# A third of the modulation moves from the stage of queries and keys to the stage of the long filters

## The chip, the cores and the metric

The kernel runs on one core of one Trainium2 chip. The metric is the device time of one execution in microseconds; the runs shown are three of the same program. Names of engines: TensorE (PE, its weight loads PEld), VectorE (DVE), ScalarE (ACT), GpSimd (POOL), and SyncE (SP), which here only issues transfers.

## The reference

Three blocks follow one another on 1024 tokens of width 1024, all in fp32. The second is a conditioned block: a vector `c` (and a second one for the context) is passed through silu and multiplied with `w_mod`, [1024, 6 x 1024], and `b_mod` is added. The result is cut into six: shift, scale and gain of the mixer and shift, scale and gain of the experts.

```python
mx = (sc @ w_mod[l] + b_mod[l])[:, None, :]
sh1, sc1, g1, sh2, sc2, g2 = jnp.split(mx, 6, axis=-1)
hx = modulate(rms_norm(x, norm1_g[l]), sh1, sc1)
yx = mixer_sublayer(hx, kc, vc, rope, ...)     # attention, long filters, fourier
x = x + g1 * yx
h2 = modulate(rms_norm(x, norm2_g[l]), sh2, sc2)
x = x + g2 * expert_choice_moe(h2, ...)
```

Only `sh1` and `sc1` are wanted before the mixer; `g1` is wanted at the mixer's end and the other three at the experts. The mixer has grouped attention (queries and keys normalised per head and turned by position), a branch with long filters that a small network makes from the position, and a branch with a Fourier transform. The network of the filters has two layers of width 64 with a sine after each; its result is multiplied with a decay and divided by the sum of its sizes.

## The kernel before

The program is a row of stages, each with lists of instructions for every engine written out by hand; an engine works through its list in order, waits on semaphores, and all engines meet at the end of a stage.

The modulation is 12 steps of 512 columns of `w_mod`. `MOD_STEPS` says how many of them each of three stages makes: 4 in the stage of the memory attention in the first block (`memory_conv_phase`), 4 in `query_key_phase`, 4 in `hyena_filter_phase`. In each the work is the same: SP loads weights; TensorE multiplies silu (two columns, for `c` and the context) with them in 8 chunks of 128 rows (`modulation_rows`; each call appears as two matmuls in the trace); the two rows of the product are copied from PSUM to SBUF; `turn_rows` turns them, 128 columns at a time, to columns (again two matmuls each in the trace); the bias is added.

`query_key_phase` ("qk" in the trace) works on five row blocks of 1024 tokens in ten units of 512. Per unit: ScalarE squares, TensorE sums the squares of a head (L2509), ScalarE takes logarithm (L2477) and exponential (L2481), VectorE multiplies with the gain (L2548) and with the cosine table (L2551), TensorE rotates (L2503), VectorE multiplies with the sine table (L2528) and adds (L2531), SP stores a finished block (L2455). TensorE makes `part(j, 0)` of the modulation after the sums of unit j and `part(j, 1)` after the rotation of unit j - 1. VectorE's first product waits for both tables; SP issues the first 2 MB of weights (`load_w(0)`) ahead of the tables, the others between the row blocks.

`hyena_filter_phase` ("filter") makes its steps in pieces of 256 columns, 1 MB of weights each, in two buffers `mod_w`: the load of piece n waits until piece n - 2 is used. Pieces 0 to 2 stand between the layers of the network. Then come eight rounds, one for each 128 positions: TensorE's taps (L2789), the sum of sizes of the round before (L2780), and one piece of the modulation; VectorE multiplies with the decay (L2838) and forms sum and difference; ScalarE takes sizes (L2910) and copies a row of the modulation (L2894). The product of a piece goes to one of two PSUM buffers, so piece n waits for the copy of piece n - 2's rows (`rows_made`). Beside this six lines of the short convolution go through: ScalarE the first tap (L2885), VectorE two more (L2813), SP loads and stores lines between the other transfers. In rounds 1, 3, 5 and 6 the first tap of lines 2 to 5 stands in ScalarE's list ahead of the sizes. After the rounds come the turn of all the rows (L2026), VectorE's reciprocal of the sum (L2857), the transposes of the gain (L2801) and the addition of the bias (L2863).

Of the kernel before, what the change touches and what calls it, by code (L numbers as in the profile page):

```python
# [12 lines left out]
ACT = mybir.ActivationFunctionType  # L13
AX = mybir.AxisListType
P = 128
T = 1024
HALF = 512
# [1993 lines left out]
            sp.wait_ge(loaded, 16 * len(pairs))  # L2011


MOD_STEPS = (4, 4, 4)


def modulation_rows(nc, acc, w, silu, cs):
# [379 lines left out]
def query_key_phase(nc, name, ident, block_ones, rot, src_rows, q_gain, k_gain, cos_d, sin_d, dst_rows, copies, w_mod, silu, bias, cols, first, n_steps):  # L2397
# [8 lines left out]
    with Phase(nc, name) as ph:  # L2406
# [5 lines left out]
        sums, moved = ([ph.ps(f"{n}{s}", [P, HALF]) for s in range(2)] for n in ("sums", "moved"))  # L2412
        rows = [ph.sb(f"rows{s}", [2, HALF]) for s in range(2)]
        made = [ph.ps(f"made{s}", [2, HALF]) for s in range(2)]
        made_cols = ph.ps("made_cols", [P, 4 * n_steps, 2])
        x_loaded, w_loaded = [ph.sem(f"x_loaded{n}") for n in range(NQ)], [ph.sem(f"w_loaded{s}") for s in range(RING)]
        gains_loaded, tables_loaded, copied, stored = ph.sem("gains_loaded"), ph.sem("tables_loaded"), ph.sem("copied"), ph.sem("stored")
        eps_ready, square_ready, sums_ready, log_ready, inv_ready = (ph.sem("eps_ready"), ph.sem("square_ready"), ph.sem("sums_ready"),
# [9 lines left out]
        @block.sync  # L2428
        def _(sp):
            def load_w(n):  # L2430
                if n >= RING:
                    sp.wait_ge(made_ready, n - RING + 1)
                sp.dma_start(w[n % RING][:, :, :], w_view[:, :, (first + n) * HALF:(first + n + 1) * HALF]).then_inc(w_loaded[n % RING], 16)

            def load_x(n):
                sp.dma_start(x[n][:, :], src_rows[n]).then_inc(x_loaded[n], 16)

            load_x(0)
            for g, v in enumerate((q_gain, k_gain)):
                for b in range(2):  # L2440
                    sp.dma_start(gains[64 * b:64 * b + 64, g:g + 1], v.rearrange("(p o) -> p o", o=1)).then_inc(gains_loaded, 16)
            load_w(0)
            sp.dma_start(cos[:, :], cos_d).then_inc(tables_loaded, 16)
            sp.dma_start(sin[:, :], sin_d).then_inc(tables_loaded, 16)
            for n in range(1, NQ):
                load_x(n)
                if n in (1, 3):
                    load_w(1 + n // 2)
            for dst, src in copies:
                sp.dma_start(dst, src).then_inc(copied, 16)  # L2450
            for n in range(3, n_steps):
                load_w(n)
            for n in range(NQ):
                sp.wait_ge(out_ready, 2 * n + 2)
                sp.dma_start(dst_rows[n], out[n][:, :]).then_inc(stored, 16)  # L2455
            sp.wait_ge(copied, 16 * len(copies))
            sp.wait_ge(stored, 16 * NQ)
# [65 lines left out]
        def _(dve):  # L2523
# [18 lines left out]
            for j in range(NU):  # L2542
                n, g = j // 2, (j // 2) // (NQ - 1)
# [14 lines left out]
            for n in range(n_steps):  # L2558
                if last_unit[n] == NU - 1:
                    copy_rows(n)  # L2560
            dve.wait_ge(turned_ready, n_steps)
            c0 = 4 * first
            tt(cols[:, c0:c0 + 4 * n_steps, :], made_cols[:, :, :],
# [79 lines left out]
def hyena_filter_phase(nc, name, ident, ones, featsT, w1, b1, w2, b2, w3, freq, decay, bias, rows, taps_w, taps_b, short, tables, table_hi,  # L2643
# [5 lines left out]
    NT, NC, NJ = T // P, rows.shape[0] // P, 8  # L2649
# [2 lines left out]
    chunks = [(1 - i // 4, i % 4) for i in range(NT)]  # L2652
    n_steps, w_view = MOD_STEPS[2], w_mod.rearrange("(c p) n -> p c n", p=P)
    conv_at = {1: 2, 3: 3, 5: 4, 6: 5}
    with Phase(nc, name) as ph:
        feats, w1_sb, w2_sb = ph.sb("feats", [E, T]), ph.sb("w1", [E, F]), ph.sb("w2", [F, F])
        w3_sb = ph.sb("w3", [F, 2 * W])
# [9 lines left out]
        acc = [ph.sb(f"acc{s}", [P, T]) for s in range(2)]  # L2667
        total = ph.sb("total", [P, W])
        mod_w = [ph.sb(f"mod_w{s}", [P, KD, HALF // 2]) for s in range(2)]
        mod_rows = ph.sb("mod_rows", [2, n_steps * HALF])  # L2670
        made = ph.ps("made", [2, 2 * P])
        mod_loaded, mod_used, cols_made = [ph.sem(f"mod_loaded{s}") for s in range(2)], ph.sem("mod_used"), ph.sem("cols_made")
        rows_made, rows_turned = ph.sem("rows_made"), ph.sem("rows_turned")
# [17 lines left out]
        def _(sp):  # L2691
# [51 lines left out]
                load_line(c + 2)  # L2743
            for i in range(2, NT):
                load_decay(i)
                if i + 3 < 2 * n_steps:
                    load_mod(i + 3)
                if i == 4:
                    store_line(2)
                    load_line(4)  # L2750
                if i == 6:
                    store_line(3)
                    load_line(5)
# [6 lines left out]
        def _(pe):  # L2760
# [23 lines left out]
            for i in range(NT):  # L2784
                e, u = chunks[i]
                if i >= 2:
                    pe.wait_ge(filt_ready, i - 1)
                for d in range(2):
                    mm = nc.tensor.matmul(taps_ps[i % 2][:, d, :], hidden[1][:, e + 2 * u * P:2 * (u + 1) * P:2], w3_sb[:, d * W:(d + 1) * W],  # L2789
                                          start=True, stop=True)  # L2790
                mm.then_inc(taps_ready, 1)
                if i >= 1:
                    sizes(i - 1)
                if i + 3 < 2 * n_steps:
                    modulation(i + 3)
            sizes(NT - 1)
            pe.wait_ge(rows_made, 2 * n_steps)
            turn_rows(nc, pre[1][:, 0:8 * n_steps].rearrange("p (b r) -> p b r", r=2), mod_rows, ident).then_inc(rows_turned, 1)
            pe.wait_ge(gain_ready, 1)
            for c in range(2):  # L2800
                tr = nc.tensor.transpose(pre[0][:, c * P:(c + 1) * P], gain[:, 256 + c * P:256 + (c + 1) * P], ident[:, :])  # L2801
# [67 lines left out]
        def _(act):  # L2869
# [21 lines left out]

            def mod_row(n):
                act.wait_ge(mod_used, n + 1)
                nc.scalar.activation(mod_rows[:, n * 2 * P:(n + 1) * 2 * P], made_in(n), ACT.Copy).then_inc(rows_made, 1)  # L2894

            first_tap(0)
            for j in range(4):
# [6 lines left out]
            for i in range(NT):  # L2904
# [3 lines left out]
                if i >= 2:  # L2908
                    act.wait_ge(summed, i - 1)
                nc.scalar.activation(size[i % 2][:, :, :], filt[i % 2][:, :, :], ACT.Abs).then_inc(size_ready, 1)  # L2910
                if i + 2 < 2 * n_steps:
                    mod_row(i + 2)
                if i + 4 < NJ:
                    high(i + 4)

        @block.gpsimd
        def _(pool):
# [3093 lines left out]
```

## Time and profile before

| | us |
|---|---|
| median of the runs shown | 4493.28 (4487.31 to 4496.62) |
| profiled execution | 4482.44 |
| its span | 4480.7 |
| TensorE busy | 3889.7 (87% of the span) |
| VectorE busy | 2656.0 (59%) |
| ScalarE busy | 1940.2 (43%) |
| GpSimd busy | 427.6 (10%) |
| stage of queries and keys, first issue to first issue of the next stage | 1290.09 to 1364.81 |
| stage of the long filters, likewise | 1691.81 to 1796.22 |

Times in the rows count from the span's start. Busy shares are means over some thirty stages with different limits; what a stage costs is read from its own rows. A matmul in fp32 appears with its length as modelled, so the distance between starts says more than the length of one.

### The profile page before, as it was taken

Reading aid. Unit: us, or ns where it says so; the run is one execution under the profiler, and the core shown is the slowest. Engines: PE = TensorE matmul, PEld = TensorE weight load, DVE = VectorE, ACT = ScalarE, POOL = GpSimd, SP = SyncE. Lnnn points to the kernel's source line nnn. Section 1 sums busy time; section 2 is a strip of 40 time slices with the busy share of each in tenths; the row PEclk is TensorE's granted clock in tenths of the full one; section 3 lists DMA queues with packets and bytes.
Section 4 is the critical chain, followed back from the end, with each engine's and each line's share of the span. In section 5 each row is a group of like instructions: output and inputs, shape, how many; then the busy total and the mean of one; then the engine's idle time right before and its main releaser. Section 6 shows DMA issues by size and latency. Waiting matters only on the chain. (4 is left out here: it accounts for less than half of the span.)

```text
span 4480.7 us, 52055 instructions
## 1 busy us (share of the span) xinstructions
PE 3889.7 (87%) x18983; PEld 3101.7 (69%) x18983; DVE 2656.0 (59%) x3156; ACT 1940.2 (43%) x2632; POOL 427.6 (10%) x327
## 2 busy tenths in 40 slices
PE   8996977799987897979839999999998898774979
PEld 6885835588845773867528888888886686553867
DVE  4335945511126775656368999999997524546552
ACT  3013732311124662224317777777775301553533
POOL 0000032320001211110000101101100400000020
PEclk9998988899998998989959999999998899896989
DMA  4324242132241006146239999999997233524441
GB/s 141 110 84 124 51 156 59 50 102 95 94 165 49 22 13 234 48 168 188 88 126 406 391 393 379 381 395 378 383 391 270 71 103 96 190 65 140 106 141 38
DMA packets 443009, 770.79 MB, mean 172 GB/s; under 512 B 107335, under 2 KB 269703, under 8 KB 441704
## 3 DMA queue, kind: packets, MB, share of 16 engines
q1 hardware_dynamic: 413880, 693.53, 44.2%
q10 hardware_dynamic: 24368, 58.47, 3.4%
q0 software_dynamic: 4608, 16.78, 1.4%
q8 instruction: 93, 1.52, 0.1%
q14 instruction: 60, 0.49, 0.0%
HBM read 647.31 MB, written 118.88 MB: 171 GB/s over the span
## 5 line engine op out<-in xcount | busy, mean ns | idle before, releaser
L71 PE MATMUL b_in_acc<-b_in_acts_hi,b_in_w_hi 128*128 128x512 f32 (+1 forms) x1456 | 572.9, 393 | 47.7 <-POOL b_in_w_lo L1168 20.5
L72 PE MATMUL b_in_acc<-b_in_acts_lo,b_in_w_hi 128*128 128x512 f32 (+1 forms) x1456 | 570.2, 392 | 0.0
L73 PE MATMUL b_in_acc<-b_in_acts_hi,b_in_w_lo 128*128 128x512 f32 (+1 forms) x1456 | 570.1, 392 | 0.0
L4227 DVE TENSOR_TENSOR experts_w_lo<-top_xT,experts_w_hi 128x2048 fp32r<-128x2048 f32 x192 | 437.3, 2290 | 62.1 <-ACT experts_w_hi L4172 62.1
L4227 DVE TENSOR_TENSOR experts_w_lo<-experts_ring,experts_w_hi 128x2048 fp32r<-128x2048 f32 x192 | 435.8, 2288 | 31.8 <-ACT experts_w_hi L4172 29.6
L66 DVE CAST b_in_w_hi<-b_in_w 128x1024 fp32r<-128x1024 f32 (+1 forms) x91 | 65.4, 719 | 638.4 <-PE b_in_acc L73 627.4
L4172 ACT ACTIVATE experts_w_hi<-top_xT 128x2048 fp32r<-128x2048 f32 x192 | 367.7, 1919 | 126.3 <-PE experts_gate L73 72.5
L4172 ACT ACTIVATE experts_w_hi<-experts_ring 128x2048 fp32r<-128x2048 f32 x192 | 367.8, 1921 | 115.3 <-PE experts_up L73 64.8
L71 PEld LDWEIGHTS b_in_acc<-b_in_acts_hi,b_in_w_hi 128*128 128x128 f32 (+1 forms) x1456 | 275.0, 189 | 111.3 <-POOL b_in_w_lo L1168 21.1
L73 PEld LDWEIGHTS b_in_acc<-b_in_acts_hi,b_in_w_lo 128*128 128x128 f32 (+1 forms) x1456 | 274.7, 189 | 59.1
L72 PEld LDWEIGHTS b_in_acc<-b_in_acts_lo,b_in_w_hi 128*128 128x128 f32 (+1 forms) x1456 | 275.0, 189 | 58.3 <-issue 0.5
L71 PE MATMUL experts_gate<-experts_w_hi,experts_xg_hi 128*128 128x512 f32 x512 | 202.2, 395 | 4.8 <-DVE experts_w_lo L4227 4.8
L71 PE MATMUL experts_y_ps<-experts_w_hi,experts_act_hi 128*128 128x512 f32 x512 | 205.3, 401 | 0.0
L71 PE MATMUL experts_up<-experts_w_hi,experts_xg_hi 128*128 128x512 f32 x512 | 200.8, 392 | 1.8 <-DVE experts_w_lo L4227 1.8
L73 PE MATMUL experts_gate<-experts_w_hi,experts_xg_lo 128*128 128x512 f32 x512 | 200.5, 392 | 0.0
L73 PE MATMUL experts_y_ps<-experts_w_hi,experts_act_lo 128*128 128x512 f32 x512 | 200.3, 391 | 0.0
L72 PE MATMUL experts_gate<-experts_w_lo,experts_xg_hi 128*128 128x512 f32 x512 | 200.2, 391 | 0.0
L760 ACT ACTIVATE b_in_out<-b_in_acc 128x512 f32<-128x512 f32 x76 | 45.5, 599 | 356.0 <-PE b_in_acc L73 355.4
L72 PE MATMUL experts_y_ps<-experts_w_lo,experts_act_hi 128*128 128x512 f32 x512 | 199.6, 390 | 0.0
L73 PE MATMUL experts_up<-experts_w_hi,experts_xg_lo 128*128 128x512 f32 x512 | 199.4, 389 | 0.0
L72 PE MATMUL experts_up<-experts_w_lo,experts_xg_hi 128*128 128x512 f32 x512 | 199.3, 389 | 0.0
L989 ACT ACT_TABLE_LOAD x8 | 10.3, 1283 | 303.3 <-DVE b_in_out L1104 293.7
(742 smaller groups left out, 8606.0 us busy)
## 6 DMA issues: line engine op xcount, KB each, us to landing
experts_ring<-in_w_gate SPq DMA_DIRECT2D x128, 1024.0 KB, 7.5
top_xT<-in_w_up SPq DMA_DIRECT2D x128, 1024.0 KB, 9.9
experts_ring<-in_w_down SPq DMA_DIRECT2D x64, 1024.0 KB, 9.5
top_xT<-in_w_down SPq DMA_DIRECT2D x64, 1024.0 KB, 9.3
b_in_w<-in_w_in SPq DMA_DIRECT2D x90, 512.0 KB, 3.9
proj<-b_in_out ACTq DMA_DIRECT2D x82, 512.0 KB, 2.7
x_spill<-top_xT SPq DMA_DIRECT2D x3, 4096.0 KB, 14.1
merge_gate<-proj SPq DMA_DIRECT2D x48, 256.0 KB, 3.9
```

Source lines behind the costliest of these rows:

```text
L66: return nc.vector.tensor_copy(hi, x)
L71: nc.tensor.matmul(out, w_hi, x_hi, start=start, stop=False)
L72: nc.tensor.matmul(out, w_hi, x_lo, start=False, stop=False)
L73: return nc.tensor.matmul(out, w_lo, x_hi, start=False, stop=stop)
L760: nc.scalar.activation(out_sb[s][0:m, at(h)], acc[s][h][0:m, :], ACT.Copy).then_inc(copied[s], 1)
L989: nc.scalar.activation(sig[s][:, at(h)], out_sb[s][:, at(h)], ACT.Sigmoid).then_inc(gate_sig[s], 1)
L4172: nc.scalar.activation(w_hi[n % HIS][:, :, :], ring[n % RING], ACT.Copy).then_inc(hi_ready, 1)
L4227: nc.vector.tensor_tensor(w_lo[n % HIS][:, :, :], ring[n % RING], w_hi[n % HIS][:, :, :].bitcast(F32), ALU.subtract).then_inc(lo_ready, 1)
```

## The change

`MOD_STEPS` becomes (4, 0, 8). The stage of queries and keys makes no modulation: no weights are loaded, and VectorE's list ends with the last sum. The stage of the long filters makes 16 pieces instead of 8. The three ahead of the rounds stay. The other 13 are spread over the eight rounds by `due`: 3; 4, 5; 6; 7, 8; 9, 10; 11; 12, 13; 14, 15. SP issues the loads of a round's pieces after the decay of that round (piece 5 after that of round 2) and before the lines. The rows are kept in three parts, a tile of their own and two rows of two tiles that are no longer read (`hidden[0]`, `turns`); ScalarE copies the row of the piece before each piece that is due. The turn goes over 32 blocks instead of 16.

```diff
@@ -2011,7 +2011,7 @@
             sp.wait_ge(loaded, 16 * len(pairs))
 
 
-MOD_STEPS = (4, 4, 4)
+MOD_STEPS = (4, 0, 8)
 
 
 def modulation_rows(nc, acc, w, silu, cs):
@@ -2412,7 +2412,7 @@
         sums, moved = ([ph.ps(f"{n}{s}", [P, HALF]) for s in range(2)] for n in ("sums", "moved"))
         rows = [ph.sb(f"rows{s}", [2, HALF]) for s in range(2)]
         made = [ph.ps(f"made{s}", [2, HALF]) for s in range(2)]
-        made_cols = ph.ps("made_cols", [P, 4 * n_steps, 2])
+        made_cols = ph.ps("made_cols", [P, max(4 * n_steps, 1), 2])
         x_loaded, w_loaded = [ph.sem(f"x_loaded{n}") for n in range(NQ)], [ph.sem(f"w_loaded{s}") for s in range(RING)]
         gains_loaded, tables_loaded, copied, stored = ph.sem("gains_loaded"), ph.sem("tables_loaded"), ph.sem("copied"), ph.sem("stored")
         eps_ready, square_ready, sums_ready, log_ready, inv_ready = (ph.sem("eps_ready"), ph.sem("square_ready"), ph.sem("sums_ready"),
@@ -2439,12 +2439,13 @@
             for g, v in enumerate((q_gain, k_gain)):
                 for b in range(2):
                     sp.dma_start(gains[64 * b:64 * b + 64, g:g + 1], v.rearrange("(p o) -> p o", o=1)).then_inc(gains_loaded, 16)
-            load_w(0)
+            if n_steps:
+                load_w(0)
             sp.dma_start(cos[:, :], cos_d).then_inc(tables_loaded, 16)
             sp.dma_start(sin[:, :], sin_d).then_inc(tables_loaded, 16)
             for n in range(1, NQ):
                 load_x(n)
-                if n in (1, 3):
+                if n_steps and n in (1, 3):
                     load_w(1 + n // 2)
             for dst, src in copies:
                 sp.dma_start(dst, src).then_inc(copied, 16)
@@ -2558,6 +2559,8 @@
             for n in range(n_steps):
                 if last_unit[n] == NU - 1:
                     copy_rows(n)
+            if not n_steps:
+                return
             dve.wait_ge(turned_ready, n_steps)
             c0 = 4 * first
             tt(cols[:, c0:c0 + 4 * n_steps, :], made_cols[:, :, :],
@@ -2652,6 +2655,8 @@
     chunks = [(1 - i // 4, i % 4) for i in range(NT)]
     n_steps, w_view = MOD_STEPS[2], w_mod.rearrange("(c p) n -> p c n", p=P)
     conv_at = {1: 2, 3: 3, 5: 4, 6: 5}
+    left = 2 * n_steps - 3
+    due = [range(3 + left * i // NT, 3 + left * (i + 1) // NT) for i in range(NT)]
     with Phase(nc, name) as ph:
         feats, w1_sb, w2_sb = ph.sb("feats", [E, T]), ph.sb("w1", [E, F]), ph.sb("w2", [F, F])
         w3_sb = ph.sb("w3", [F, 2 * W])
@@ -2667,7 +2672,8 @@
         acc = [ph.sb(f"acc{s}", [P, T]) for s in range(2)]
         total = ph.sb("total", [P, W])
         mod_w = [ph.sb(f"mod_w{s}", [P, KD, HALF // 2]) for s in range(2)]
-        mod_rows = ph.sb("mod_rows", [2, n_steps * HALF])
+        row_parts = [ph.sb("mod_rows", [2, 2 * T])[:, :], hidden[0][0:2, :], turns[0:2, :]]
+        row_at = [(part, c0) for part in row_parts for c0 in range(0, part.shape[1], 2 * P)]
         made = ph.ps("made", [2, 2 * P])
         mod_loaded, mod_used, cols_made = [ph.sem(f"mod_loaded{s}") for s in range(2)], ph.sem("mod_used"), ph.sem("cols_made")
         rows_made, rows_turned = ph.sem("rows_made"), ph.sem("rows_turned")
@@ -2743,8 +2749,11 @@
                 load_line(c + 2)
             for i in range(2, NT):
                 load_decay(i)
-                if i + 3 < 2 * n_steps:
-                    load_mod(i + 3)
+                if i == 2 and due[1][-1] >= 5:
+                    load_mod(5)
+                for n in due[i]:
+                    if n >= 5:
+                        load_mod(n)
                 if i == 4:
                     store_line(2)
                     load_line(4)
@@ -2791,11 +2800,16 @@
                 mm.then_inc(taps_ready, 1)
                 if i >= 1:
                     sizes(i - 1)
-                if i + 3 < 2 * n_steps:
-                    modulation(i + 3)
+                for n in due[i]:
+                    modulation(n)
             sizes(NT - 1)
             pe.wait_ge(rows_made, 2 * n_steps)
-            turn_rows(nc, pre[1][:, 0:8 * n_steps].rearrange("p (b r) -> p b r", r=2), mod_rows, ident).then_inc(rows_turned, 1)
+            b0 = 0
+            for part in row_parts:
+                bn = part.shape[1] // P
+                tr = turn_rows(nc, pre[1][:, 2 * b0:2 * (b0 + bn)].rearrange("p (b r) -> p b r", r=2), part, ident)
+                b0 += bn
+            tr.then_inc(rows_turned, 1)
             pe.wait_ge(gain_ready, 1)
             for c in range(2):
                 tr = nc.tensor.transpose(pre[0][:, c * P:(c + 1) * P], gain[:, 256 + c * P:256 + (c + 1) * P], ident[:, :])
@@ -2891,7 +2905,8 @@
 
             def mod_row(n):
                 act.wait_ge(mod_used, n + 1)
-                nc.scalar.activation(mod_rows[:, n * 2 * P:(n + 1) * 2 * P], made_in(n), ACT.Copy).then_inc(rows_made, 1)
+                part, c0 = row_at[n]
+                nc.scalar.activation(part[:, c0:c0 + 2 * P], made_in(n), ACT.Copy).then_inc(rows_made, 1)
 
             first_tap(0)
             for j in range(4):
@@ -2908,10 +2923,11 @@
                 if i >= 2:
                     act.wait_ge(summed, i - 1)
                 nc.scalar.activation(size[i % 2][:, :, :], filt[i % 2][:, :, :], ACT.Abs).then_inc(size_ready, 1)
-                if i + 2 < 2 * n_steps:
-                    mod_row(i + 2)
+                for n in due[i]:
+                    mod_row(n - 1)
                 if i + 4 < NJ:
                     high(i + 4)
+            mod_row(2 * n_steps - 1)
 
         @block.gpsimd
         def _(pool):
```

## Rows read from the trace of the kernel before

**Rows 1.** Timeline, queries and keys, one unit: start us, length us, engine, line, operation, count.
```profile
1310.11 1.12 PE L2509 MATMUL qk_sums<-qk_square,top_squares 128*128 128x512 f32 x2
...
1312.65 0.75 DVE L2548 SCALAR_TENSOR_TENSOR qk_xn<-qk_x,qk_gains,qk_inv 128x512 f32<-128x512 f32 x1 [2.00 <-ACT qk_inv L2481]
...
1313.44 0.69 DVE L2551 TENSOR_TENSOR qk_cos_part<-qk_xn,qk_cos 128x512 f32<-128x512 f32 x1
...
1314.14 0.69 DVE L2528 TENSOR_TENSOR qk_sin_part<-qk_moved,qk_sin 128x512 f32<-128x512 f32 x1
1314.93 0.69 DVE L2531 TENSOR_TENSOR qk_out<-qk_cos_part,qk_sin_part 128x512 f32<-128x512 f32 x1
...
1314.98 1.13 PE L2509 MATMUL qk_sums<-qk_square,top_squares 128*128 128x512 f32 x2
```

**Rows 2.** Timeline, beginning of the same stage.
```profile
1292.94 0.59 SPq L2433 DMA_DIRECT2D qk_w<-in_w_mod  x1
...
1297.05 0.63 ACT L2481 ACTIVATE qk_inv<-qk_logs 128x512 f32<-128x512 f32 x1
...
1303.74 0.75 DVE L2548 SCALAR_TENSOR_TENSOR qk_xn<-qk_x,qk_gains,qk_inv 128x512 f32<-128x512 f32 x1 [13.51 <-DMA qk_sin<-in_grid_sin]
```

**Rows 3.** Timeline, end of the same stage and SP's first issue of the next.
```profile
1361.79 0.32 SPq L2455 DMA_DIRECT2D k<-qk_out  x1
...
1364.81 1.12 SPq L1510 DMA_DIRECT2D gqa_k_raw<-k  x2
```

**Rows 4.** Timeline, long filters, first products of four rounds on TensorE.
```profile
1740.00 1.99 PE L2789 MATMUL filter_taps<-filter_w,filter_hidden 64*128 64x512 f32 x4
...
1747.38 1.99 PE L2789 MATMUL filter_taps<-filter_w,filter_hidden 64*128 64x512 f32 x4
...
1769.52 1.99 PE L2789 MATMUL filter_taps<-filter_w,filter_hidden 64*128 64x512 f32 x4
...
1773.35 1.99 PE L2789 MATMUL filter_taps<-filter_w,filter_hidden 64*128 64x512 f32 x4
```

**Rows 5.** Timeline, end of the long filters.
```profile
1783.97 2.59 PE L2780 MATMUL filter_norm<-filter_size,top_squares 128*128 128x512 f32 x4 [2.88 <-ACT filter_size L2910]
...
1786.49 6.98 PE L2026 MATMUL filter_pre<-top_squares,filter_mod_rows 2*128 2x2 f32 x32
...
1787.87 3.34 DVE L2857 RECIPROCAL hy_gain<-filter_total 128x512 f32<-128x512 f32 x1
```

**Rows 6.** Timeline, queries and keys, a sum matmul near the end.
```profile
1351.77 2.07 PE L2509 MATMUL qk_sums<-qk_square,top_squares 128*128 128x512 f32 x2
```

**Rows 7.** DMA issues of 1738:1742, then of 1754:1758: KB each, median us to landing.
```profile
filter_mod_w<-in_w_mod SPq DMA_DIRECT2D x1, 1024.0 KB, 10.6
...
filter_mod_w<-in_w_mod SPq DMA_DIRECT2D x1, 1024.0 KB, 5.8
...
filter_line<-proj SPq DMA_DIRECT2D x1, 512.0 KB, 7.3
```

**Rows 8.** Timeline of SP, long filters: three issues.
```profile
1740.10 0.38 SPq L2710 DMA_DIRECT2D filter_mod_w<-in_w_mod  x1
...
1754.86 0.38 SPq L2710 DMA_DIRECT2D filter_mod_w<-in_w_mod  x1
...
1755.90 0.43 SPq L2693 DMA_DIRECT2D filter_line<-proj  x1
```

**Rows 9.** Timeline of ScalarE, long filters: first tap of a line, and a row copy.
```profile
1744.83 1.24 ACT L2885 ACTIVATE filter_acc<-filter_line,filter_bias,filter_taps 128x1024 f32<-128x1024 f32 x1 [4.64 <-DMA filter_line<-proj]
...
1746.92 0.36 ACT L2894 ACTIVATE filter_mod_rows<-filter_pre 2x256 f32<-2x256 f32 x1
```

**Rows 10.** Timeline, long filters: piece 2 on TensorE, ahead of the loop.
```profile
1728.06 6.54 PE L2020 MATMUL filter_made<-filter_mod_w,modulation_silu 128*2 128x256 f32 x16 [5.68 <-DMA filter_mod_w<-in_w_mod]
```

**Rows 11.** Stretch: length, busy us (count) of PE, PEld, DVE, ACT, POOL, granted clock, DMA share, GB/s.
```profile
1790.00:1793.40 3.40, 3.40 (x17) 3.38 (x16) 1.21 (x1) 0.00 (x0) 0.00 (x0) 0.50 0.00 0
```

**Rows 12.** Timeline, queries and keys: a turn of one block of rows.
```profile
1333.91 1.05 PE L2026 MATMUL qk_made_cols<-top_squares,qk_rows 2*128 2x2 f32 x8 [1.12 <-DVE qk_rows L2537]
```

## Prediction

> **What bounds the kernel now.** I read four views, in this order: the timeline of the stage of queries and keys; the timeline of the stage of the long filters with SP's own rows; the transfers of both; the granted clock of short stretches. The two stages follow one another with the grouped attention between them, and each ends before the next begins. So the change is worth what the first gets shorter less what the second gets longer.
>
> In the stage of queries and keys TensorE sets the pace: one unit (half a row block) takes 4.87 us from one sum matmul to the next, and inside it are the block's own two products and six or seven modulation matmuls [rows 1]. VectorE's four operations of a unit, 0.75 and three of 0.69, leave it idle for a third of that time. The beginning is set by transfers: VectorE's first product waits until 1303.74 for the sine table, which queues behind the first 2 MB of modulation weights, though its other operand is done at 1297.68 [rows 2]. The stage ends with the store of the last block: issued at 1361.79, next stage at 1364.81 [rows 3].
>
> In the stage of the long filters the rounds of the loop follow each other on TensorE without a gap: a round with one piece of the modulation takes 7.38 us, one without 3.83 [rows 4]. So a piece costs 3.55 us of the path. At the end stands a long run of tiny matmuls, in which the rows are turned to columns: 32 in 6.98 us, 0.218 each, and the transposes of the gain wait behind it on TensorE. The reciprocal that these need is ready at 1791.21, before the run ends at 1793.47 [rows 5].
>
> **The stage of queries and keys, after.** The 64 modulation matmuls, 8 MB of weights, four row copies, four turns and the last addition go. What is left of TensorE's unit is two products of 1.12 us; VectorE becomes the bound. Its order per unit is product, cosine, sine and sum of the block before: from [rows 1], 0.79 to the cosine, 0.70 to the sine, 0.79 to the sum, and 0.79 to the next product as the same kind of dependence, 3.07 together. The loop through the other engines (sum matmul to product 2.54 us, product 0.75, rotation 1.1, for two units) gives 2.2 a unit and doesn't bind.
>
> The start: the tables are issued some 0.6 us sooner and no longer behind 2 MB; VectorE can begin when the exponential ends, at about 1298.0 [rows 2]. Nine units of 3.07 bring the last product to 1325.6, its cosine, the two sines and sums end 4.5 us later, 1330.2 (0.79 + 0.70 + 0.79 + 0.75 + 0.79 + 0.69). With 3.05 us for store and next stage [rows 3] the next stage starts at 1333.2: 31.5 us gained, the most that can be had. Against it stands the clock. The sum matmuls take 2.07 us instead of 1.12 where the clock is at its lower level [rows 6], so a unit would be 4.1 us of TensorE: nine of these from the first rotation (1298.9) and the tail of 3.5 us give a next stage at 1339.8, a gain of 25. With its modulation gone TensorE would be busy 0.73 of the time (2.24 of 3.07), and it comes to the stage idle; I take low units for about a third of the stage, 3 us: **a gain of 28.5 us**, bounds 25 and 31.5.
>
> **The stage of the long filters, after.** Sixteen pieces instead of eight. The first taps to change are those of round 1, at 1740.00; until then everything stands as before. From there TensorE has seven rounds of 3.83, twelve pieces of 3.55 (due lists 4,5; 6; 7,8; 9,10; 11; 12,13; 14,15) and the last sums, 1.93: 26.8 + 42.6 + 1.9 = 71.3 us, if nothing waits. That would end at 1811.3; the same work ended at 1786.49 before, with 2.88 us of idle time and slower sums at its end that now have cover [rows 5].
>
> Waits come on top. Two weight buffers mean that the load of piece n is issued when piece n-2 is done. For most pieces one other piece and one round lie between, 7.38 us, and a load that meets no others lands in 5.8 [rows 7]: covered. Two places are not.
>
> Piece 5 moves from round 2 to round 1, right behind piece 4, which ends at 1747.4. Its load can't go sooner than now, at 1740.10 [rows 8], and took 10.6 us, behind the two lines and two stores that SP issues just before it [rows 7]: it lands at 1750.7. **3.3 us of wait.**
>
> Piece 13 needs the row copy of piece 11, by the ring of product buffers. ScalarE makes that copy in round 6 behind the first tap of line 5 and the sizes. The load of line 5 stands on SP behind those of pieces 12 and 13, and piece 13's waits for piece 11 to be used, which is the start of round 6. As now with piece 7 and line 4 (1754.86 and 1755.90, line landed 7.3 later [rows 7, 8]), the line lands 8.4 us after that, and from first tap to end of the row copy ScalarE takes 2.45 [rows 9]: 10.9. TensorE would be ready after 3.83 + 3.55 = 7.4. **3.5 us of wait**; none if the line comes in 5, 5.6 if it takes the 10.6 of piece 5's load.
>
> After such idle time the clock is low for a while: 5.68 us idle, and the next 16 matmuls took 6.54 us, 3.0 more than a piece of the rounds [rows 10]. I take 2 us for each of the two waits, since these are shorter, bounds 0 and 3: **4 us**.
>
> The turn has 64 matmuls. Before, it ran at the lower clock throughout, granted 0.50 of 2.4 GHz [rows 11]; in the first stage eight of them took 1.05 us, 0.13 each, at the upper [rows 12]. Now TensorE comes to it busy, at the upper level: 8.4 us if it stays there, 14.0 at the lower. Since 7 us of such matmuls didn't raise the clock before, I take it to fall in the run: 11, which is **4.0 more** than the 6.98 of before.
>
> Sum: 1740.0 + 71.3 + 3.3 + 3.5 + 4.0 + 11.0 = 1833.1 against 1793.5, **39.6 us longer**. Bounds: 29.5 (no wait for the line, no clock, turn at 8.4) and 46.7 (line late, both pieces low, turn at 14).
>
> Other edits cost nothing on the path: eight more row copies of 0.36 us lie on ScalarE inside rounds of 7 to 11 us; the decays moved behind weight loads on SP are issued a round before VectorE wants them; the addition at the end, twice as wide, adds nothing that counts.
>
> **Rule against row.** In [rows 10] an idle 5.68 us was followed by almost a whole piece at the lower level. The Trainium skill, page "TensorE: Matmul & The Clock Gate", section "HAM oscillation — how this bites in real kernels", says of bursts of matmuls parted by waits for transfers that the clock falls in each wait and each burst starts cold. The trace agrees with it in that row. By the rule both pieces behind waits would cost the full 3.0, 2.0 more than in my sum: +13.1 net, 4506.
>
> **Net.** 39.6 - 28.5 = +11.1 us. The profiled execution took 4482.44, so 4493.5 by its own time; the median of the runs shown lies 10.84 higher, 4493.28, and gives **4504.4**. About 0.2%, 9 us, is what a measurement of this kernel can tell from no change.
>
> **Rivals.**
> The clock holds: TensorE, now denser in one stage, never falls after the waits (-4.0), turns at 8.4 (-2.6), and the first stage loses nothing to it (-3.0): +1.5 us, 4495, not slower. For it: [rows 4] and the equal rounds between its first and last show no slowed piece. Against: [rows 6, 10, 11]. It decides from about 2 us of the 9.6.
>
> Line 5 is in time, as its transfer is half a megabyte in a queue that holds little else: no second wait and no cold piece, -5.5: +5.6, 4499, no difference that can be told. For: the later lines need not all take 7.3. Against: the same order of load, store, line gave 7.3.
>
> The ring starves: loads take the 10.6 us of piece 5's, each of the pieces 8 to 11 and 13 to 15 waits 10.6 - 7.4 = 3.2, some 22 us more: 4526. For: the one load already in company took that long. Against: two stores and two lines stand right in front of that one only, and piece 7's took 5.8 [rows 7]; later ones meet at most a line, a store and a decay.
>
> That it comes out faster by over 9 us needs less than 31.5 - 9 = 22.5 us in the filters, where eight pieces alone are 28.4 and only 3.5 of idle time is won back; I see no way to it.
>
> **How the numbers follow.** Forecast 0.56, with bounds of -2 (29.5 less 31.5) and +22 (46.7 less 25); clock holds 0.20; line in time 0.14; starved 0.10. Of the forecast's own cases three in four lie above 9 us, 0.42; with the starved case and a little of the third that makes slower 0.54. Same takes the clock case, most of the line's and the rest of the forecast's, 0.44; faster 0.02. The range runs from the bounds' low end, 4491, to 4516, and leaves out the starved case and the far tails.
>
> **What will show it.** In the first stage: VectorE back to back from about 1298, units of 3.1 to 4.1 us, next stage at 1333 to 1340. In the second: waits of about 3 us ahead of pieces 5 and 13, the second released by ScalarE's row copy after line 5's first tap; rounds of 7.4 and 10.9 elsewhere; the run of 64 tiny matmuls between 8.4 and 14 us. The prediction is wrong if the first stage is bound by TensorE throughout, if loads land later than 7.4 us after issue in every round, or if no wait at piece 13 is seen.

## The result, and the profile after

The changed kernel took 4499.6 us (median of 9 runs, 4495.26 to 4508.4) where the kernel before took 4487.93 (9 runs of the same session); the ratio is 1.0026, 95% interval 1.0015 to 1.0037. That is 11.7 us slower, interval 6.7 to 16.6. The profiled execution has a span of 4498.8 us.

The first stage now runs from 1292.43 to 1335.38, 42.95 us in place of 74.72. Its timeline shows VectorE's first product with the exponential that feeds it, one unit on VectorE, TensorE's last rotation and the end of the stage:

```profile
1299.21 0.63 ACT L2482 ACTIVATE qk_inv<-qk_logs 128x512 f32<-128x512 f32 x1
...
1300.80 0.75 DVE L2549 SCALAR_TENSOR_TENSOR qk_xn<-qk_x,qk_gains,qk_inv 128x512 f32<-128x512 f32 x1 [8.23 <-DMA qk_sin<-in_grid_sin]
...
1312.88 0.75 DVE L2549 SCALAR_TENSOR_TENSOR qk_xn<-qk_x,qk_gains,qk_inv 128x512 f32<-128x512 f32 x1
...
1313.66 0.69 DVE L2552 TENSOR_TENSOR qk_cos_part<-qk_xn,qk_cos 128x512 f32<-128x512 f32 x1
...
1314.27 0.68 DVE L2529 TENSOR_TENSOR qk_sin_part<-qk_moved,qk_sin 128x512 f32<-128x512 f32 x1
...
1315.06 0.69 DVE L2532 TENSOR_TENSOR qk_out<-qk_cos_part,qk_sin_part 128x512 f32<-128x512 f32 x1
...
1315.88 0.75 DVE L2549 SCALAR_TENSOR_TENSOR qk_xn<-qk_x,qk_gains,qk_inv 128x512 f32<-128x512 f32 x1
...
1328.72 2.07 PE L2504 MATMUL qk_moved<-qk_xn,top_squares 128*128 128x512 f32 x2 [1.88 <-DVE qk_xn L2549]
...
1332.35 0.32 SPq L2456 DMA_DIRECT2D k<-qk_out  x1
1335.38 1.12 SPq L1510 DMA_DIRECT2D gqa_k_raw<-k  x2
```

Against [rows 1]: VectorE's four operations follow each other without a gap, one unit is 3.00 us from product to product where TensorE needed 4.87. The first product still waits for the sine table: it starts at 1300.80, 0.96 after the exponential ends. The last store goes out at 1332.35, the next stage begins 3.03 later, as in [rows 3].

The second stage runs from 1658.64 to 1802.45, 143.81 us in place of 104.41. TensorE's timeline at the two waits that were forecast, pieces 5 and 13:

```profile
1717.46 5.30 PE L2020 MATMUL filter_pre<-filter_mod_w,modulation_silu 128*2 128x256 f32 x16 [2.84 <-DMA filter_mod_w<-in_w_mod]
...
1770.07 6.40 PE L2020 MATMUL filter_pre<-filter_mod_w,modulation_silu 128*2 128x256 f32 x16 [3.50 <-ACT filter_hidden L2909]
```

The timeline of all engines ahead of the second of them, the issue of line 5 and ScalarE's first tap, sizes and row copy:

```profile
1760.28 0.42 SPq L2699 DMA_DIRECT2D filter_line<-proj  x1
...
1767.48 1.24 ACT L2899 ACTIVATE filter_acc<-filter_line,filter_bias,filter_taps 128x1024 f32<-128x1024 f32 x1 [11.03 <-DMA filter_line<-proj]
1768.62 1.04 ACT L2925 ACTIVATE filter_size<-filter_filt 128x1024 f32<-128x1024 f32 x1
...
1769.57 0.36 ACT L2909 ACTIVATE filter_hidden<-filter_pre 2x256 f32<-2x256 f32 x1
```

Piece 5 (at 1717.46) starts after 2.84 us of idle time that a transfer ended, piece 13 (at 1770.07) after 3.50 that ScalarE's row copy ended. Line 5 is issued at 1760.28, the first tap starts 7.2 us later, and the row copy follows behind tap and sizes, just ahead of the piece. Both pieces are slow: 5.30 and 6.40 us, where the others inside the rounds take 3.62. The turn at the end:

```profile
1789.15 3.73 PE L2026 MATMUL filter_pre<-top_squares,filter_mod_rows 2*128 2x2 f32 x32
...
1792.74 3.50 PE L2026 MATMUL filter_pre<-top_squares,filter_hidden 2*128 2x2 f32 x16
...
1796.11 3.55 PE L2026 MATMUL filter_pre<-top_squares,filter_turns 2*128 2x2 f32 x16
...
1799.59 0.69 PE L2815 MATMUL filter_pre<-top_squares,hy_gain 128*128 128x128 f32 x2
```

The 32 tiny matmuls of the first line take 3.6 us from start to start and the next 32 take 6.85, then the transposes of the gain can go: 10.44 us for 64 in place of the 6.98 for 32 of [rows 5]. The view of stretches, with the columns of [rows 11], gives the clock of the first stage's beginning, middle and end, of pieces 5 and 13, and of the two halves of the turn:

```profile
1296.00:1304.00 8.00, 6.18 (x7) 2.33 (x8) 1.59 (x3) 4.18 (x8) 0.00 (x0) 0.50 0.89 350
1304.00:1328.00 24.00, 15.85 (x32) 5.13 (x30) 21.83 (x33) 13.88 (x23) 0.00 (x0) 0.99 0.27 108
1328.00:1335.00 7.00, 2.07 (x2) 0.50 (x2) 4.04 (x6) 0.00 (x0) 0.00 (x0) 0.54 0.37 150
...
1717.40:1722.70 5.30, 5.24 (x17) 1.64 (x17) 0.00 (x0) 0.00 (x0) 1.00 (x1) 0.68 0.56 201
...
1770.00:1776.40 6.40, 6.33 (x16) 1.85 (x16) 1.32 (x2) 0.19 (x1) 0.00 (x0) 0.55 0.17 60
...
1789.10:1792.70 3.60, 3.60 (x33) 3.55 (x32) 3.37 (x3) 0.00 (x0) 0.00 (x0) 1.00 0.00 0
1792.70:1799.60 6.90, 6.90 (x35) 6.88 (x34) 1.18 (x1) 0.00 (x0) 0.00 (x0) 0.51 0.00 0
```

The first stage ran at the lower level until about 1304 (0.50 of 2.4 GHz), at the upper one from there to 1328 (0.99) with TensorE busy for two thirds of the time, and mostly at the lower one after 1328 (0.54), where TensorE has only the last rotation left (2.07 us). Neither low stretch held VectorE: in the first it waited for the sine table, and in the second the rotation ended at 1330.79, when VectorE came to need it (1330.84). Pieces 5 and 13 got 0.68 and 0.55. The first half of the turn got 1.00, the second 0.51, with TensorE busy all the time by the profile in both.

### The profile page after: what moved, and what is told of

Same layout as the page of the kernel before. It is cut to its first block and busy times, and to the rows that moved or that the text cites. A ratio compares the mean times of both kernels' runs of the same rounds, so it can differ in the third digit from the quotient of the medians.

```text
span 4498.8 us, 52193 instructions
## 1 busy us (share of the span) xinstructions
PE 3895.3 (87%) x19047; PEld 3116.0 (69%) x19047; DVE 2649.8 (59%) x3151; ACT 1943.3 (43%) x2640; POOL 432.3 (10%) x327
```

## The experiments

Each run was timed against the kernel before on the same chip; the table has the ratio with its interval and, from the profiled execution, the length of the two stages from first issue to first issue of the next. Lengths of the stages say more than ratios here, as the intervals are some 8 to 14 us wide. But each is from one execution: with the same lists the first stage took 74.72 us before and 77.39 in e2, and without modulation 42.37 to 42.95 in seven kernels; the second took 104.41 before and 103.37 in e1, whose lists there differ by one small copy. A microsecond or two between two kernels shows nothing by itself.

| kernel | queries and keys, us | long filters, us | both against before | ratio (95%) |
|---|---|---|---|---|
| before | 74.72 | 104.41 | 0 | 1 |
| changed | 42.95 | 143.81 | +7.6 | 1.0026 (1.0015 to 1.0037) |
| e1 first half alone | 42.62 | 103.37 | -33.1 | 0.9931 (0.9916 to 0.9946) |
| e2 second half alone | 77.39 | 141.54 | +39.8 | 1.0099 (1.0084 to 1.0115) |
| e3 line 5 early | 42.37 | 137.66 | +0.9 | 1.0009 (1.0000 to 1.0018) |
| e4 piece 5 later | 42.47 | 139.32 | +2.7 | 1.0011 (1.0002 to 1.0020) |
| e5 half the turn in the wait | 42.69 | 138.94 | +2.5 | 1.0017 (1.0006 to 1.0028) |
| e6 no waits, turn early | 42.74 | 135.73 | -0.7 | 1.0009 (1.0000 to 1.0019) |
| e7 as e6, steps 1 and 7 | 42.70 | 129.41 | -7.0 | 0.9997 (0.9988 to 1.0006) |
| e8 as e6, steps 2 and 6 | 59.40 | 120.36 | +0.6 | 1.0006 (0.9996 to 1.0016) |
| e9 no waits, turn late | 42.66 | 131.97 | -4.5 | 1.0005 (0.9995 to 1.0015) |
| e10 as e9, steps 1 and 7 | 43.00 | 122.05 | -14.1 | 0.9972 (0.9961 to 0.9983) |

**e1, the first half alone.** The last four steps of the modulation are left out, their columns are the bias.

```diff
-MOD_STEPS = (4, 0, 8)
+MOD_STEPS = (4, 0, 4)
...
+            nc.vector.tensor_copy(cols[:, 32:48, :], mod_bias[:, 32:48]...)
```

> Only the first half of the change: the stage of queries and keys makes no modulation, the stage of the long filters makes its four steps as in the kernel before (steps 4 to 7), and the last four steps are left out, their columns holding the bias alone. Theory (VectorE's four operations bind the stage once the modulation is gone): that stage takes 43.0 us from first issue to first issue of the next, against 74.7 before, and the kernel is 31 to 32 us faster than before. Rival (the lower clock makes TensorE the bound in some executions): a stage of 46 to 50 us and 25 to 29 us faster. The stage of the long filters must stay at 104.4 plus 0.2 us.

The stage took 42.62 us, the whole 0.69% less than before, 31 us (24 to 38). The theory holds in the profiled execution: the gain is the full 32.1 us of the stage, and nothing of it was lost to the clock. The stage of the long filters took 103.37 us, 1.0 less than before where 0.2 more was expected; its turn, the same 32 tiny matmuls as in [rows 5], ran at 0.92 of the clock here:

```profile
1755.60 4.02 PE L2026 MATMUL filter_pre<-top_squares,filter_mod_rows 2*128 2x2 f32 x32
```

So the 6.98 us of before are what one execution had, and not fixed.

**e2, the second half alone.**

```diff
-MOD_STEPS = (4, 0, 8)
+MOD_STEPS = (4, 4, 8)
...
-... M["cols"], sum(MOD_STEPS[:2]))
+... M["cols"], MOD_STEPS[0])
```

> Only the second half: the stage of queries and keys makes its four steps as before, and the stage of the long filters makes eight, these four again and the last four. Theory: the stage of the long filters takes 143.8 us as in the changed kernel, 39.4 more than before, and the kernel is 39 us slower than before, with TensorE idle about 3 us ahead of piece 5 and 3.5 us ahead of piece 13. Rival (part of the loss comes from what the stage of queries and keys leaves behind, or the profiled execution was an odd one): less than 36 or more than 43.

Pieces 5 and 13 on TensorE:

```profile
1754.63 3.62 PE L2020 MATMUL filter_pre<-filter_mod_w,modulation_silu 128*2 128x256 f32 x16 [3.67 <-DMA filter_mod_w<-in_w_mod]
...
1806.00 6.06 PE L2020 MATMUL filter_pre<-filter_mod_w,modulation_silu 128*2 128x256 f32 x16 [3.94 <-ACT filter_hidden L2909]
```

The long filters took 141.54 us, 37.1 more than before and 2.3 less than in the changed kernel, with 3.67 us of idle time ahead of piece 5 and 3.94 ahead of piece 13. The whole was 44 us slower (38 to 52), which agrees with 39 and doesn't exclude the rival's 43 and more. The two waits come whatever the first stage does; piece 5 kept its 3.62 us in this execution (granted 1.00), so what a wait costs in clock differs from run to run. Together e1 and e2 give +6.7 by their stages and +13 by their ratios; the changed kernel has +7.6 and +11.7. The halves add, within what the stages scatter.

**e3, line 5 early.**

```diff
                 load_decay(i)
+                if i == 6:
+                    store_line(3)
+                    load_line(5)
                 ... loads of the pieces of round i
-                if i == 6:
-                    store_line(3)
-                    load_line(5)
```

> The changed kernel with one thing moved in SP's list: store of line 3 and load of line 5 ahead of the weight loads of round 6. Theory (the row copy behind line 5's first tap holds piece 13): the wait of 3.5 us ahead of piece 13 goes, and with it the 2.8 us that the piece lost to the lower clock; 5 to 6.5 us faster than the changed kernel, so 5 to 7 us slower than before. Rival (the weights of piece 13 are as late): the wait stays above 2 us, now released by the transfer, and the time stays within 2 us of the changed kernel's.

Pieces 12 and 13 on TensorE:

```profile
1777.37 3.62 PE L2020 MATMUL filter_made<-filter_mod_w,modulation_silu 128*2 128x256 f32 x16
1780.82 3.62 PE L2020 MATMUL filter_pre<-filter_mod_w,modulation_silu 128*2 128x256 f32 x16
```

Piece 13 follows piece 12 at once and takes 3.62 us. The stage is 6.15 shorter than in the changed kernel: the wait of 3.50 and the 2.78 that piece 13 lost to the clock, but for 0.13. So the row copy behind the line held it, and not its weights. The whole came to 4 us slower than before (0 to 8); the 5 to 7 expected lie in that interval, the changed kernel's 11.7 does not.

**e4, piece 5 later.**

```diff
-    due = [range(3 + left * i // NT, 3 + left * (i + 1) // NT) for i in range(NT)]
+    starts = [3, 4, 5, 7, 9, 11, 13, 15, 16]
+    due = [range(starts[i], starts[i + 1]) for i in range(NT)]
```

> The changed kernel with other due lists: 3; 4; 5, 6; 7, 8; 9, 10; 11, 12; 13, 14; 15, so piece 5 stands in round 2 as before. Theory (piece 5's load of 10 us is what round 1 waited for): the wait of 2.8 us ahead of piece 5 goes, and the 1.7 us that the piece lost to the lower clock; the wait behind line 5 stays, now ahead of piece 14: 4 to 5 us faster than the changed kernel. Rival (the wait moves to piece 6, whose load starts when piece 4 is done): less than 1.5 us faster.

Pieces 5 and 6, both in round 2:

```profile
1723.05 3.62 PE L2020 MATMUL filter_pre<-filter_mod_w,modulation_silu 128*2 128x256 f32 x16
1726.50 3.62 PE L2020 MATMUL filter_made<-filter_mod_w,modulation_silu 128*2 128x256 f32 x16
```

No wait, neither at piece 5 nor at piece 6, and no slow piece; the stage is 4.5 us shorter, as the theory has it. The other wait stays, now in front of piece 14:

```profile
1773.52 5.30 PE L2020 MATMUL filter_made<-filter_mod_w,modulation_silu 128*2 128x256 f32 x16 [3.52 <-ACT filter_turns L2910]
```

The whole was 5 us slower than before (1 to 9), so some 7 faster than the changed kernel; 4 to 5 were expected, which the interval holds.

**e5, half the turn in the wait.** The turn writes to columns of `pre[0]` that nothing else uses, and its first part stands ahead of piece 13.

```diff
                 for n in due[i]:
+                    if n == 13:
+                        turn_part(0)
                     modulation(n)
```

> The changed kernel with the first half of the turn (32 of 64 tiny matmuls) moved into the wait ahead of piece 13, into columns of its own. Theory (the wait is free time, and at the end the clock falls only after some 3.6 us of tiny matmuls): 3.5 us of tiny matmuls hide in the wait, the end keeps the 32 that ran at the upper level, so its slow half of 6.9 us goes: 6 to 7.5 us faster than the changed kernel. Rival (tiny matmuls run slow wherever they stand, and keep the clock low for what follows): they overrun the wait, piece 13 stays slow, the end shrinks by half of 10.4: 3 to 4.5 us faster.

The 32 tiny matmuls, piece 13, and the transposes of the gain after the rest of the turn:

```profile
1764.91 4.55 PE L2026 MATMUL filter_pre<-top_squares,filter_mod_rows 2*128 2x2 f32 x32
1769.39 6.09 PE L2020 MATMUL filter_pre<-filter_mod_w,modulation_silu 128*2 128x256 f32 x16
...
1792.95 0.69 PE L2824 MATMUL filter_pre<-top_squares,hy_gain 128*128 128x128 f32 x2 [0.82 <-DVE hy_gain L2880]
```

The stage is 4.9 us shorter, less than the theory's 6 and more than the rival's 4.5; the whole was 7.6 us slower than before (3 to 13), some 4 faster than the changed kernel. The tiny matmuls took 4.55 and overran the wait by one microsecond; piece 13 was as slow as without them (6.09, granted 0.59), so TensorE's work in the wait did nothing for the clock, as the rival said. Slow wherever they stand, as it also said, they were not: they got 0.80 of the clock in the wait and 0.93 at the end. At the end from the start of what is left of the turn to the transposes it is 4.78 us (1788.17 to 1792.95) in place of 10.44, and the last 0.82 of that is a wait for the reciprocal.

**e6, no waits.** e3 and e4 together, and three quarters of the turn in rounds 6 and 7.

```diff
+                if i == 6:
+                    turn_part(0)
+                if i == 7:
+                    turn_part(1)
```

> The changed kernel with line 5 early, piece 5 in round 2, and the first three quarters of the turn in rounds 6 and 7. Theory (the losses are separate and add): the stage of the long filters falls from 143.8 by 6.2, 4.5 and 3.3 (48 tiny matmuls inside the rounds at 0.11 each in place of 0.21) to 129 to 131 us, and the kernel is 6 to 7 us faster than before. Rival (the waits cover each other, or tiny matmuls pull the clock down inside the rounds): 133 to 138 us, and no faster than before.

The rival was right: 135.73 us, not 129 to 131, and 4 us slower than before (0 to 9). TensorE from the first part of the turn on, and the transposes at the end:

```profile
1773.66 3.73 PE L2026 MATMUL filter_pre<-top_squares,filter_mod_rows 2*128 2x2 f32 x32
1777.32 3.78 PE L2809 MATMUL filter_taps<-filter_w,filter_hidden 64*128 64x512 f32 x4
1781.03 3.50 PE L2790 MATMUL filter_norm<-filter_size,top_squares 128*128 128x512 f32 x4
...
1796.57 0.69 PE L2827 MATMUL filter_pre<-top_squares,hy_gain 128*128 128x128 f32 x2 [2.84 <-DVE hy_gain L2883]
```

Behind the 32 tiny matmuls the taps and the sums of round 7 take 3.78 and 3.50 us, where they take 1.99 and 1.98 elsewhere. The stretches of the tiny matmuls and of these two:

```profile
1773.60:1777.30 3.70, 3.70 (x33) 3.64 (x32) 0.00 (x0) 0.00 (x0) 0.00 (x0) 1.00 0.97 311
1777.30:1784.40 7.10, 7.10 (x9) 2.33 (x9) 2.52 (x3) 1.32 (x2) 0.00 (x0) 0.52 0.17 69
```

The tiny matmuls ran at the upper level and the clock fell behind them, which is the second half of the rival; in e9, where no tiny matmuls stand ahead of round 7, its taps and sums take 1.99 and 1.98 us. And where the turn at the end became short, TensorE waited 2.84 us for the reciprocal, which the long turn had covered.

**e7, one step back in the first stage.** As e6, with the weights of that step loaded behind the row blocks and its eight chunks in units 4 to 9; the due lists are fitted to 14 pieces.

```diff
-MOD_STEPS = (4, 0, 8)
+MOD_STEPS = (4, 1, 7)
...
-    part = lambda j, k: blocks[len(blocks) * (2 * j + k) // (2 * NU):...]
+    part = lambda j, k: [] if slot(j, k) < 0 or j < 4 else blocks[len(blocks) * slot(j, k) // slots:...]
...
-            if n_steps:
-                load_w(0)
...
-                if n_steps and n in (1, 3):
-                    load_w(1 + n // 2)
+            for n in range(n_steps):
+                load_w(n)
             for dst, src in copies:
```

> As the run without waits, but with one step of the modulation back in the stage of queries and keys, its weights loaded behind all else and its matmuls in units 4 to 9, and seven in the long filters. Theory (with VectorE as its bound TensorE has 0.9 us free in a unit there): the stage of queries and keys takes 43 to 45 us, the long filters 121 to 123, the kernel is 12 to 14 us faster than before. Rival (any modulation in that stage lengthens it by its full 7 us): 49 to 50 us, 7 to 8 us faster.

The first stage took 42.70 us: one step costs nothing there, TensorE has the time while VectorE sets the pace, and the turn at the end hides behind the last store. The long filters took 129.41, not 121 to 123, with the early turn of e6 in them, and the whole was level with before (-5 to +3 us): the 12 to 14 us expected were missed, and the rival's 7 to 8 too.

**e8, two steps back.** As e7, from unit 3 on; 12 pieces are left to the long filters, and of their turn 32 of 48 tiny matmuls stand in round 6.

```diff
-MOD_STEPS = (4, 0, 8)
+MOD_STEPS = (4, 2, 6)
```

> As the run before with two steps in the stage of queries and keys, in units 3 to 9, and six in the long filters. Theory: TensorE becomes the bound there again in those units (3.8 to 4.1 us against VectorE's 3.0), so the stage takes 49 to 52 us; the long filters fall to 113 to 115; 12 to 15 us faster than before, within 2 us of the split of one and seven. Rival (the free time holds two steps): 45 us and 19 to 21 us faster.

59.40 us, worse than either expectation; the long filters took 120.36, not 113 to 115, and the whole was 3 us slower than before (-2 to +7), where 12 to 15 faster was expected. TensorE's first chunk of the modulation and the turn of the first step:

```profile
1314.19 1.36 PE L2020 MATMUL qk_made<-qk_w,modulation_silu 128*2 128x512 f32 x2 [4.28 <-DMA qk_w<-in_w_mod]
...
1337.72 1.05 PE L2026 MATMUL qk_made_cols<-top_squares,qk_rows 2*128 2x2 f32 x8 [1.98 <-DVE qk_rows L2536]
```

Started in unit 3, TensorE waited 4.28 us for the weights, with all later sums and rotations behind that wait; then it was busy nearly without a gap (33.8 of the 36 us from 1314 to 1350), and the turn in the middle waited for VectorE's copy. The choice of unit 3 was mine; a later start wasn't tried.

**e9, no waits, turn late.** e3 and e4 together, the turn as the change has it.

> The changed kernel with line 5 early and piece 5 in round 2, and the whole turn at the end, as the change has it. Theory (the two waits are separate, and it was the early turn that cost the run without waits its gain: 7.3 us of taps and sums at the lower clock in place of 4.0 behind the tiny matmuls, and a wait of 2.8 for the reciprocal where the end became short): the stage of the long filters takes 132 to 134 us, less than the 135.7 with the early turn, and the kernel is 1 to 4 us faster than the latter. Rival (the two waits are in part one loss, so that either mend already takes most of it): 136 us or more.

The taps and sums of round 7 on TensorE:

```profile
1771.33 1.99 PE L2799 MATMUL filter_taps<-filter_w,filter_hidden 64*128 64x512 f32 x4
1773.24 1.98 PE L2790 MATMUL filter_norm<-filter_size,top_squares 128*128 128x512 f32 x4
```

131.97 us, within 132 to 134 but for rounding, 11.8 less than the changed kernel: 6.15 and 4.5 add, with one microsecond more, most of it from the turn (9.75 us here, 10.44 there). The early turn of e6 cost 3.8. The ratio, 1.0005, is not to be told from that of e6.

**e10, the best.** e9 with steps 1 and 7.

> The split of one and seven steps with line 5 early and piece 5 in round 2, and the whole turn (56 matmuls) at the end. Theory: the stage of queries and keys 42.7 us as in the other run with this split; the long filters 9 us less than with eight steps, 123 to 125; together 12 us less than before, and the kernel 8 to 14 us faster than before. Rival (what the stages lose in their rows doesn't come back in the time of the whole, as the other run with this split was only 1.3 us faster than before where its two stages gave 7): within 5 us of before.

43.00 and 122.05 us (123 to 125 expected), 14.1 less than before in the two stages, and 12.6 us faster (8 to 18) as a whole; the rival's 5 us lie outside that interval.

## Why the prediction was right

It gave +11.1 us and the time came out 11.7 longer. The long filters came out at the size that it gave them, and for its reasons; the first stage didn't, and 4 us that no term of the sum holds made up for it.

The long filters: 39.6 longer forecast, 39.4 in the profile. From the taps of round 1 (1707.17) to the end of the last sums (1789.15) it is 81.98 us, the sum had 82.1. Of that the waits were 2.84 and 3.50 (forecast 3.3 and 3.5), shown by e4 and e3 to be what was named, the load of piece 5 and the row copy behind line 5. The clock took 1.7 and 2.8 from the two pieces, together 4.5 where the sum had 4. The turn took 10.44 (forecast 11). That the ring of two buffers doesn't starve shows in the other rounds: the loads of pieces 6 to 14 landed 4.8 to 5.8 us after their issue and that of piece 15 6.8, under the 7.2 us from issue to first use that the tightest of them have.

The clock in waits: the Trainium skill's page "TensorE: Matmul & The Clock Gate", section "HAM oscillation — how this bites in real kernels", has the bursts of its example, which waits for transfers part, each start cold, that is at the lower level. The trace agrees with it in part: piece 13 nearly did (1770.07 to 1776.4, 6.33 us at 0.55 of the clock), piece 5 lost 1.7 of the 2.8 that piece 13 lost, and in e2 piece 5 lost nothing behind 3.67 us of idle time. Here a wholly cold piece was an upper bound, and the sum's 2 us each lay below it.

The first stage: 28.5 gained forecast, 31.8 measured. The step that missed is "I take low units for about a third of the stage, 3 us": the clock was low at both ends of the stage, but VectorE waited for nothing there that the clock had slowed, and between them it was at the upper level. So the stage came out at the bound named as the most that can be had. Two smaller differences nearly cancel in it: the first product began 0.46 us later than worked out, as the sine table and not the exponential released it, and a unit took 3.01 us, not 3.07. The end at 1335.38 less the later start of 2.34 is 1333.04, where 1333.2 was worked out.

So the two stages are +7.6 us, not +11.1, and the measured 11.7 holds 4 more that no row of the two stages has. The interval of this ratio (6.7 to 16.6) includes 7.6, but all eleven kernels measured 1.5 to 7 us more against before than their two stages give. The one profile of before was a quick one: 4482.44 us against a median of 4487.93, and the 480 us just ahead of the first stage, the same program in every kernel, took 0.2 to 4.1 us longer in all eleven others. That alone doesn't give the 4 us, since the ratios come from medians and only the two stages' lengths from that profile. The rest of a span outside the two stages is 4301.6 us before, 4312.0 in the changed kernel and 4304.6 to 4318.2 in the ten others; no stage there holds the 4 us in all of them, and these runs don't settle where they come from. That the forecast of the whole came within a microsecond is luck: it was nearer than its steps deserve. The time itself, 4499.6, lies 4.8 below the 4504.4, since before's median over nine executions is 5.35 below that of the three it started from.

Of the rivals: the clock did hold through the middle of the first stage, but not in the second, where that rival needed it too. The line was late. The ring didn't starve. Two numbers of the working are off, and the forecast doesn't rest on them: by [rows 1] VectorE is idle for 42% of a unit, not a third, and a line that took 10.6 us would have cost 6.7 us of wait, not 5.6, as it is issued a microsecond behind the weights (the upper bound would be 23 us, not 22).

## What to carry to other kernels

Work moved to another stage costs there what the bound of that stage makes of it. A step of the modulation cost some 8 to 10 us in a stage where TensorE set the pace (31.8 us gained for four in the first stage, 39.4 lost for four in the second), and the first one left in a stage where VectorE set it cost nothing that can be told (43.00 us in e10, 42.66 in e9). So move only what the first stage has no free time for: e10, with one step left there, is the only whole kernel here that beats before. A second step took TensorE back to being the bound, and with a late load it cost 16.7 us (e8 against e7).

An engine's list is worked through in order, so a load that waits for its buffer holds every load behind it. Follow such a load through all the lists, down to who waits for what it feeds: the load of piece 13 held half a megabyte of an unrelated line, the line held ScalarE, and ScalarE's row copy held TensorE for 3.5 us. And mends that add up on paper must be tried together, as the early turn took back part of what the missing waits gave.

## What the runs showed of the hardware

Very small matmuls, 2 rows by 128 of weights with two output columns, fill TensorE by the profile (busy 3.60 of 3.60 us), and yet the clock fell behind a run of them: to 0.51 in the second half of the changed kernel's turn, to 0.52 for real products of round 7 in e6. How far into the run it fell differed. In e4 the first 32 already took 4.4 us; in e10 48 took 5.6 us, and the last eight ran at the lower level:

```profile
1775.70:1779.30 3.60, 3.60 (x33) 3.56 (x32) 3.38 (x3) 0.00 (x0) 0.00 (x0) 1.00 0.00 0
1779.30:1781.30 2.00, 2.00 (x18) 2.00 (x18) 1.17 (x1) 0.00 (x0) 0.00 (x0) 0.90 0.00 0
1781.30:1783.10 1.80, 1.80 (x9) 1.78 (x10) 0.00 (x0) 0.00 (x0) 0.00 (x0) 0.50 0.00 0
```

The middle of the first stage, with products of 512 columns for two thirds of the time, was at 0.99. In these rows the clock can't be read off the busy share that the profile shows.

What a short wait cost in clock differed as well. Behind 2.84 us of idle time sixteen products took 5.30 us at 0.68, behind 3.50 us 6.33 at 0.55, and behind 3.67 us 3.62 at 1.00 (e2).
